# Attention stage of a fused layer: steps by head pairs and query-tile parts, output matmuls of two heads alternating on TensorE's column halves

**Profile.** The page is one execution under the profiler, slowest core; times in us unless marked ns, Lnnn a source line. Parts: engine busy times, 40 slices in busy tenths (PEclk is TensorE's granted clock), DMA queues, the critical chain, the costliest instruction groups (busy, mean ns, idle before and its releaser), DMA issues. The chain is left out here.

```text
span 3025.6 us, 40625 instructions
## 1 busy us (share of the span) xinstructions
PE 2618.1 (87%) x15117; PEld 2280.5 (75%) x15117; DVE 2236.7 (74%) x3784; ACT 1046.5 (35%) x1515; POOL 697.2 (23%) x582
## 2 busy tenths in 40 slices
PE   4979999998899999598785238799999999999995
PEld 3967777777777777398685238698999999898984
DVE  2556666662476677523479999599999999999997
ACT  3224444442243333221332138333333333333332
POOL 0000000000365566100000038232323232323230
PEclk7989999999899999799897669899999999999997
DMA  6421112112323222332211005899999999999994
GB/s 253 169 103 46 60 46 77 53 52 102 124 72 121 72 87 78 134 150 91 105 42 42 14 41 238 346 410 410 399 404 397 403 398 403 398 401 400 400 402 193
DMA packets 147402, 615.36 MB, mean 203 GB/s; under 512 B 13104, under 2 KB 72272, under 8 KB 84432
## 3 DMA queue, kind: packets, MB, share of 16 engines
q1 hardware_dynamic: 110128, 345.26, 30.5%
q0 software_dynamic: 36864, 268.45, 21.6%
q10 hardware_dynamic: 288, 0.03, 0.0%
HBM read 557.29 MB, written 56.41 MB: 203 GB/s over the span
## 5 line engine op out<-in xcount | busy, mean ns | idle before, releaser
L2076 POOL DMA_INDIRECT p_uv<-in_uv_rows,merged x256 | 331.0, 1293 | 736.3 <-DVE merged L2228 660.6
L2090 PE MATMUL p_pa<-h2D,w_hi 128*128 128x384 f32 x1024 | 345.7, 338 | 9.5 <-PEq L2309 8.8
L2092 PE MATMUL p_pa<-h2D,w_lo 128*128 128x384 f32 x1024 | 345.3, 337 | 0.0
L2091 PE MATMUL p_pa<-h2D,w_hi 128*128 128x384 f32 x1024 | 345.1, 337 | 0.0
L2228 DVE SCALAR_TENSOR_TENSOR merged<-p_uv,p_sw,merged 128x1024 f32<-128x1024 f32 x256 | 328.9, 1285 | 9.2
L2127 ACT ACTIVATE w_hi<-w_raw 128x2048 fp32r<-128x2048 f32 x126 | 241.5, 1917 | 267.2 <-PE p_py L2106 246.8
L2214 DVE CUSTOM_DVE_ANT_0 p_uv<-p_uv,merged 128x1024 f32<-128x1024 f32 x256 | 307.3, 1219 | 14.7 <-DMA p_uv<-in_uv_rows,merged 14.7
L2104 PE MATMUL p_py<-w_hi,p_wh 128*128 128x512 f32 x768 | 303.9, 396 | 6.7 <-DVE w_lo L2192 6.7
L2192 DVE TENSOR_TENSOR w_lo<-w_raw,w_hi 128x2048 fp32r<-128x2048 f32 x126 | 288.5, 2289 | 27.8 <-ACT w_hi L2127 27.7
L105 DVE TENSOR_TENSOR w_lo<-w_raw,w_hi 128x2048 fp32r<-128x2048 f32 x64 | 150.7, 2356 | 208.4 <-ACT w_hi L100 208.2
L2105 PE MATMUL p_py<-w_lo,p_wh 128*128 128x512 f32 x768 | 303.5, 395 | 0.0
(11 more groups left out here) (351 smaller groups left out, 5972.5 us busy)
## 6 DMA issues: line engine op xcount, KB each, us to landing
w_raw<-in_w_stream SPq DMA_DIRECT2D x190, 1024.0 KB
g_dram<-e_st SPq DMA_DIRECT2D x6, 4096.0 KB, 11.3
p_g<-g_dram SPq DMA_DIRECT2D x64, 384.0 KB
t_ada<-in_w_ada SPq DMA_DIRECT2D x16, 1024.0 KB, 10.1
xc_dram<-c_xc SPq DMA_DIRECT2D x8, 1284.0 KB, 4.5
s_xx<-xc_dram SPq DMA_DIRECT2D x8, 642.0 KB, 6.0
s_bc<-xc_dram SPq DMA_DIRECT2D x8, 642.0 KB, 8.0
gate_dram<-s_gst SPq DMA_DIRECT2D x16, 320.0 KB, 5.2
```

Source lines behind the costliest of these rows:

```text
L2076: nc.gpsimd.indirect_dma_start(uv[:, k % RING, :], None, K.uv_rows, bass.IndirectOffsetOnAxis(K.sidx[:, t, c:c + 1], 0)).then_inc(K.gather ...
L2090: nc.tensor.matmul(ps_a[m][:, :], wh[:, k, cols], K.h2D[0][:, k, :], start=k == 0, stop=False)
L2091: nc.tensor.matmul(ps_a[m][:, :], wh[:, k, cols], K.h2D[1][:, k, :], start=False, stop=False)
L2092: mm = nc.tensor.matmul(ps_a[m][:, :], wl[:, k, cols], K.h2D[0][:, k, :], start=False, stop=k == KD - 1)
```

**Old kernel.**

- time, median of 3 runs: 3030.18 us (3029.78 to 3034.5)
- profiled execution, its own time: 3027.34 us
- span of the profile: 3025.6 us
- attention stage, about: 228 to 686 us of the span
- TensorE busy in 228 to 686 us: 430.83 us of 458
- VectorE busy there: 292.22 us
- ScalarE busy there: 197.03 us
- granted TensorE clock there: 1.00

**Reference program.**

```python
SEQ = 128; DEC_SEQ = 512; PAST_LEN = 128
N_HEADS = 16; N_KV_HEADS = 4; HEAD_DIM = 64; Q_BLOCK = 128

def attend(q, k, v):
    bsz, tq = q.shape[:2]
    nq = tq // Q_BLOCK
    g = N_HEADS // N_KV_HEADS
    qb = q.reshape(bsz, nq, Q_BLOCK, N_KV_HEADS, g, HEAD_DIM).transpose(1, 0, 2, 3, 4, 5)
    scale = HEAD_DIM ** -0.5

    def blk(qi):
        s = jnp.einsum('bqkgd,bskd->bkgqs', qi, k).astype(jnp.float32) * scale
        p = jax.nn.softmax(s, axis=-1).astype(v.dtype)
        return jnp.einsum('bkgqs,bskd->bqkgd', p, v)

    o = lax.map(blk, qb)
    return o.transpose(1, 0, 2, 3, 4, 5).reshape(bsz, tq, N_HEADS * HEAD_DIM)
```

**Change tried.** The steps are reordered: heads go in pairs, and each pair in two parts, query tiles 0 to 2 of both heads and then tiles 3 and 4 of both heads. In a pair's ten steps the context tiles are now steps 0 and 3; before they were steps 0 and 5. `pv` is called once for each part, two steps after its last step (steps 7 and 11 of the pair's ten, counted from 0), and multiplies both heads, 256 query columns at a time: the even head's output lies in PSUM partitions 0 to 63, the odd head's in 64 to 127, and the matmuls alternate between them. The probabilities' buffers are laid out by part; the output copies span all 128 partitions and halve in number. What runs beside it, by step number, stays.

```diff
--- before.py
+++ after.py
@@ -666,11 +666,17 @@
     sem = K.phase_semaphores(ctx)
     sb = lambda n, s, d=F32: ctx.enter_context(nc.sbuf_tensor(n, s, d))
     SCALE = float(HD) ** -0.5
-    STEPS = [(h, qt) for h in range(NH) for qt in range(NT)]
+
+    QTS = ((0, 1, 2), (3, 4))
+    STEPS = [(2 * hp + e, qt) for hp in range(NH // 2) for half in range(2) for e in range(2) for qt in QTS[half]]
+    PARTS = [(hp, half) for hp in range(NH // 2) for half in range(2)]
+    BEGIN = {2 * NT * hp + 6 * half: i for i, (hp, half) in enumerate(PARTS)}
+    END = {2 * NT * hp + (9 if half else 5): i for i, (hp, half) in enumerate(PARTS)}
+    part_of = lambda j: 2 * (STEPS[j][0] // 2) + (STEPS[j][1] > 2)
     J = len(STEPS)
     KW = TH
     prob = [sb(f"a_p{i}", [P, 2 * KW]) for i in range(2)]
-    PT = [sb(f"a_pT{i}", [P, NT, T]) for i in range(2)]
+    PT = [sb(f"a_pT{i}", [P, 2, NT, 2 * P]) for i in range(2)]; PT0 = sb("a_pTfirst", [P, 2, P])
     nb = sb("a_nb", [P, J]); nmax = sb("a_nmax", [P, J]); sm = sb("a_sum", [P, J]); rc = sb("a_rc", [P, J])
     ps_s = ctx.enter_context(nc.psum_tensor("a_ps", [P, 2, 512], F32))
     ps_t = ctx.enter_context(nc.psum_tensor("a_pst", [P, 8, P], F32))
@@ -745,16 +751,20 @@
                     mm = nc.tensor.transpose(ps_t[:, kt, :], prob[j % 2][:, kt * P:(kt + 1) * P], K.ident[:, :])
                 mm.then_inc(pT_done, 1)
 
-            def pv(h):
-                rows = slice(64 * (h % 2), 64 * (h % 2) + 64)
-                kv = slice((h // 4) * HD, (h // 4 + 1) * HD)
-                pe.wait_ge(ptev, NT * (h + 1))
-                if h:
-                    pe.wait_ge(oev, 2 * h)
-                nc.tensor.matmul(ps_o[rows, 0, 0:P], K.vals[:, 0, kv], PT[h % 2][:, 0, 0:P], start=True, stop=True)
+            def pv(i):
+                hp, half = PARTS[i]
+                kv = slice((hp // 2) * HD, (hp // 2 + 1) * HD)
+                rows = [slice(64 * e, 64 * e + 64) for e in range(2)]
+                pe.wait_ge(ptev, 2 * NT * hp + (10 if half else 6))
+                if i >= 2:
+                    pe.wait_ge(oev, i - 1)
+                if half == 0:
+                    for e in range(2):
+                        nc.tensor.matmul(ps_o[rows[e], i % 2, 2 * P:3 * P], K.vals[:, 0, kv], PT0[:, e, :], start=True, stop=True)
                 for kt in range(NT):
-                    mm = nc.tensor.matmul(ps_o[rows, 1, 0:4 * P], K.vals[:, kt + 1, kv], PT[h % 2][:, kt, P:T],
-                                          start=(kt == 0), stop=(kt == NT - 1))
+                    for e in range(2):
+                        mm = nc.tensor.matmul(ps_o[rows[e], i % 2, 0:2 * P], K.vals[:, kt + 1, kv], PT[i % 2][:, e, kt, :],
+                                              start=(kt == 0), stop=(kt == NT - 1))
                 mm.then_inc(pv_done, 1)
 
             def piece(p):
@@ -778,8 +788,8 @@
             for j in range(J + 2):
                 if j < J:
                     qk(j)
-                if j >= 2 and STEPS[j - 2][1] == NT - 1:
-                    pv(STEPS[j - 2][0])
+                if j - 2 in END:
+                    pv(END[j - 2])
                 if 1 <= j <= J:
                     transposes(j - 1)
                 if j < J:
@@ -796,11 +806,13 @@
                 dve.wait_ge(rc_done, j + 1)
                 nc.vector.tensor_scalar(probs(j), probs(j), rc[:, j:j + 1], None, ALU.mult).then_inc(pn_done, 1)
 
-            def output(h):
-                rows = slice(64 * (h % 2), 64 * (h % 2) + 64)
-                dve.wait_ge(pv_done, h + 1)
-                nc.vector.tensor_copy(K.QT[rows, h // 2, 0:P], ps_o[rows, 0, 0:P]).then_inc(oev, 1)
-                nc.vector.tensor_copy(K.QT[rows, h // 2, P:T], ps_o[rows, 1, 0:4 * P]).then_inc(oev, 1)
+            def output(i):
+                hp, half = PARTS[i]
+                dve.wait_ge(pv_done, i + 1)
+                if half == 0:
+                    nc.vector.tensor_copy(K.QT[:, hp, 0:P], ps_o[:, i % 2, 2 * P:3 * P])
+                at = P + 2 * P * half
+                nc.vector.tensor_copy(K.QT[:, hp, at:at + 2 * P], ps_o[:, i % 2, 0:2 * P]).then_inc(oev, 1)
 
             def convolve(i):
 
@@ -829,8 +841,8 @@
                     convolve(i)
                 if j < J:
                     normalise(j)
-                if j >= 3 and STEPS[j - 3][1] == NT - 1:
-                    output(STEPS[j - 3][0])
+                if j - 3 in END:
+                    output(END[j - 3])
                 if j >= NT and j % NT == 1:
                     u = j // NT - 1
                     S.lo(dve, U_SSD + u + 2, u % 2)
@@ -842,10 +854,14 @@
             def evacuate(j):
                 h, qt = STEPS[j]
                 act.wait_ge(pT_done, j + 1)
-                if h >= 2 and qt == 0:
-                    act.wait_ge(pv_done, h - 1)
-                n = NT if qt else 1
-                nc.scalar.activation(PT[h % 2][:, 0:n, qt * P:(qt + 1) * P], ps_t[:, 0:n, :], ACT.Copy).then_inc(ptev, 1)
+                i = part_of(j)
+                if j in BEGIN and i >= 2:
+                    act.wait_ge(pv_done, i - 1)
+                if qt:
+                    at = P * ((qt - 1) % 2)
+                    nc.scalar.activation(PT[i % 2][:, h % 2, :, at:at + P], ps_t[:, 0:NT, :], ACT.Copy).then_inc(ptev, 1)
+                else:
+                    nc.scalar.activation(PT0[:, h % 2, :], ps_t[:, 0, :], ACT.Copy).then_inc(ptev, 1)
 
             def conv_input(m):
                 act.wait_ge(pj_mm, m + 1)
```

**Outcome.** Run time went up by 0.96%.

The changed kernel takes 3059.68 us, the median of 5 runs (3056.28 to 3070.01), against 3030.18 us before (the median): a ratio of 1.0096, 95% interval 1.0078 to 1.0114. It is about 29 us slower.

The account below looks back on a forecast made before the run. The prediction held the stage bound by TensorE, whose work hides the softmax chain and convolution bursts. Its terms, -35 + 31 + 16 - 2 = +10 us, gave 3040 us, range 3027 to 3052.

Parts of the forecast that it names:

- The saving on the column halves: Output matmuls on TensorE: 256 columns take about 0.11 us, a pair 2.65 + 2.3 instead of 9.3 us; 35 us less.
- waits eat the saving: TensorE in the stage: 31 us given back at step 5 and 16 us around SiLU and the tail, against 35 saved.
- the gap that opens at step 5: Full tile with a convolution burst, output matmuls a step later: TensorE 4.3 us idle, 3.9 more, 31 us in eight pairs.
- the steps around SiLU (steps 1 and 2) and the stage's tail: ScalarE and VectorE chain ends last: some 2 of 2.35 us saved lost seven times, 2 us at the tail; 16 us.
- The small tile at step 3: Step 3 of a pair becomes small and drops about 0.25 us of its wait, 2 us in all.
- the 0.36 us of the bracket: TensorE idle time that step 5 leaves in the kernel before, where output matmuls cover the convolution burst.

**Why the direction was right and the size wrong.**

**Outcome and main cause.** The change made the kernel 29 us slower (3059.68 against 3030.18 us), where 3040 us was forecast, with 3052 as the upper bound. Two things did it. The output matmuls (probabilities times values, on TensorE) had covered a burst of convolution work on VectorE; halved and moved one step later they no longer do, and the waits that open consume the whole saving. And behind these waits TensorE's granted clock falls from 1.00 to 0.50, where it had been 1.00 before the change. The second is the larger part of the slowdown: with otherwise useless matmuls put into the waits, the clock stayed at 1.00 and the kernel took 3037.8 us, 21.9 us less than without them. The remaining 6.4 us (the kernel before took 3031.4 us beside that run) are in the main the waits' excess over the saved work: 5.7 us lie between the stage's first and last score matmul. Steps below are those of a pair of heads, ten, counted from 0.

**The saving on the column halves was right.** The prediction took about 0.11 us for 256 columns from a phase in which four column groups ran side by side, 4.95 us for a pair of heads instead of 9.3. The trace after shows about 0.113 us each, and 2.53 us for the first part and about 2.3 for the second. (The row it rests on has 64 instructions in 3.63 us, 0.057 us each and not the 0.052 written; twice 0.057 is 0.11 as well.) The runs show matmuls on the two halves side by side: 20 instructions take 2.26 us when they alternate and 3.60 us when one head follows the other, where instructions of the same head start 0.21 to 0.22 us apart.

**That waits eat the saving was right.** The prediction put 31 us on the gap that opens at step 5, where a full tile meets a convolution burst with no output matmuls beside it, and 16 us on the steps around SiLU (steps 1 and 2) and the stage's tail. At full clock, with the waits filled, steps 1 and 2 together went from 16.25 to 15.90 us, so 2 of 2.35 us saved were indeed lost; step 5 took 3.36 us, as computed (1.27 us of scores, then the next scores 2.1 us after them), and the normalised probabilities came 6.05 us after the scores, where 6.06 was taken.

The run in which one head's output matmuls follow the other's instead of alternating must be read with care. It has 1.34 us more of them in each of 16 parts, 21 us of TensorE work, and took 3059.5 us, the same time as with alternation. Only half of that is eaten by waits: steps 1 and 2 take 15.89 us together, against 15.90. The other half, 1.34 us in step 7, was balanced by the clock, which did not fall after the SiLU step in that kernel (step 3 took 5.02 us instead of 6.55, step 6 9.66 instead of 9.47).

**The step that failed: the clock was taken as fixed.** The sum priced every step at the granted clock of 1.00 that the stage showed before, though it forecast 4.3 us of idleness within steps 5 and 6. After the first wait of 1.33 us, scores took 2.50 us instead of 1.34 and the following projection matmuls ran at half clock until about 314 us in that pair: step 6 took 9.47 us, and 8.18 with the waits filled. After the wait of 2.3 us at the end of step 2, step 3 took 6.55 us against 5.02. That is 1.29 us eight times and 1.53 us seven times, 21 us, and it agrees with the 21.9 us measured on the whole kernel. Without the falls of the clock the forecast holds: 3037.8 us measured, 3040 predicted. So a new gap cost more than its own length here: the granted clock was 1.00 before it and 0.50 behind it.

**Two terms were a little off.** The forecast was +10 us for waits less savings. In pairs with the waits filled it is 58.63 - 57.96 = 0.67 us a pair, 5 us in eight. The small tile at step 3 was to save 0.25 us of waiting; in fact a wait of 0.83 us in step 4 went and one of 0.30 us came in step 3, 0.5 us less. And the gap at step 5 grew by about 3.7 us, not 3.9: the idle time before was taken as the 0.36 us of the bracket, but counted from start to start, as the 4.3 us after were, it was 0.61 us (step 5 took 1.55 us with 0.94 us of work).

**What is shown of the burst.** With the convolution's vector operations cut to 8 of 642 columns, the changed kernel took 3011.9 us and the kernel before with the same cut 3020.7: the sign turned. So the bursts are what the old placement of the matmuls had covered, and they carry most of the loss. The gap of 1.3 us in front of step 6's scores (they wait for the exponential of step 5) remains with short bursts, and the clock fell behind it too. Shifting the cover did not help: a projection piece moved into step 5 from step 7 opened a gap of 2.38 us in step 7, and the kernel took 3060.8 us, and with the normalisation put ahead of the burst on VectorE the loss moved in part to step 2, and the kernel took 3051.4 us. That some spread of pieces and bursts would let the halves pay stays open.

**What to carry to other kernels.**

Before shortening work on the bounding engine, look at what that work hides: walk one period of the pipeline step by step, and find the longest chain on the other engines that begins and ends inside it. If the shorter work opens a gap on TensorE, price it twice: its own length, and the slower work behind it (here the granted clock was 0.50 behind the gaps of 1.33 and 2.29 us, and that cost 1.3 and 1.5 us more for each). A quick test tells the two apart: fill the gap with matmuls that nobody reads and see whether the kernel gets faster (here by 21.9 us). And when two variants take the same time, compare their granted clocks before concluding that the work between them is free.

**What the runs showed of the hardware.**

In the changed kernel the granted clock went from 1.00 to 0.50 behind the wait of 1.33 us at the end of step 5 in all eight pairs, and behind the one of 2.29 us at the end of step 2 in the seven pairs that have it; in the kernel with short bursts it did so behind the wait of 1.32 or 1.33 us in all eight. In the kernel before, whose waits from 228 to 686 us were 22 of up to 1.0 us for an exponential, 16 of up to 0.8 us for a normalisation and one of 1.1 us, it stayed at 1.00 throughout. The length alone does not explain the falls. Without alternation, a wait of 1.63 us at the end of step 2 left the clock at 1.00 in seven pairs, and the one of 1.32 us at the end of step 5 brought it down in each. With the normalisation moved ahead, the same wait of 1.33 us left it at 1.00 in two pairs of eight, and with a projection piece moved to step 5 a wait of 2.29 us did so in two of seven. The kernels with and without alternation, which at a clock of 1.00 would differ by about 1.3 us a pair (the estimate above, 59.97 against 58.63), both come to 61.45 us with it falling; whether that is chance or the falls pull different work to one length stays open.

In the run with one head after the other, matmuls of the two heads overlapped on the column halves around the seam between the heads, although they are not interleaved: in step 7 of the second pair the second head's first instruction starts at 320.17, the first head's last only at 320.81. The 20 instructions took 3.60 us, less than twenty times 0.215 (half of the 0.43 us for 512 columns), which is 4.3 us.
